# Prompt attention by key blocks, with the two heads of a pair side by side on halves of the array

## The chip, the cores and the metric

The kernel runs on one core of a Trainium2 chip. The metric is the device time of one launch, in microseconds. Engines are named as in the profile: PE (TensorE matmul), PEld (its weight load), DVE (VectorE), ACT (ScalarE), POOL (GpSimd), SP (SyncE, which issues the transfers). Each engine works through its own instructions in the order in which they are written; semaphores tie the engines together.

## The reference, cut to what matters

One step of a two-layer decoder for a prompt group (512 positions) and a sample group (8 x 4 positions). The second layer is a stick-breaking attention with 16 heads of 64 dimensions, and the change touches that layer for the prompt group:

```
def stick_breaking(q, k, v, bias, q_pos, k_pos):
...
        z = jnp.einsum('bqhd,bkhd->bhqk', qi.astype(jnp.float32), k32) * scale + bias32
        mask = (k_pos[None, :] < pi[:, None])[None, None]
        log_1mb = jnp.where(mask, jax.nn.log_sigmoid(-z), 0.0)
        after = lax.cumsum(log_1mb, axis=3, reverse=True) - log_1mb
        w = jnp.where(mask, jnp.exp(jax.nn.log_sigmoid(z) + after), 0.0)
        return jnp.einsum('bhqk,bkhd->bqhd', w, v32)
...
    q, gate = jnp.split(xn @ w_in, 2, axis=-1)
    o = stick_breaking(q.reshape(b_, t, N_HEADS, HEAD_DIM), k_all, v_all, bias, q_pos, k_pos)
    return (o.reshape(b_, t, E_B) * jax.nn.silu(gate)) @ w_out
```

With softplus(z) = max(z, 0) + ln(1 + exp(-|z|)), the weight of a key is exp(z minus the sum of softplus over this key and all later visible keys).

## The kernel before

Tokens lie along the free dimension, features along the partitions. A weight panel of 128 output columns (1024 x 128) is loaded to `raw`, scaled by POOL (`scale`, L681), split by ACT into a high part `w_hi` (L858) and by DVE into the rest `w_lo` (L1581), in a ring of 4 slots; the splitting runs 3 panels ahead of the products. `products` (L1172) multiplies 8 blocks `kt` of 128 input features, three products each, in two halves of 272 tokens: 6 matmuls for a block, 48 for a panel.

In the stage of the change 8 steps are taken, one for each pair of heads, and a ninth that closes. In step i the four panels of pair i (keys, values, queries, gate) are multiplied, and the attention of pair i-1 is done between them. The two heads of a pair lie on partitions 0 to 63 and 64 to 127 of `kt_t` (keys) and `qt_t` (queries). For each head the key blocks `kb` of 128 keys are taken from the last to the first; the block sees the queries from its own position on, so the widths `w` of the four blocks are 128, 256, 384 and 512 columns. Before the change the eight blocks `n` of a pair are taken one by one, four of head 0, then four of head 1, and for each block:

- `logits` (PE, L1341): keys times queries, 64 rows deep, into one of two banks `zb`; then a mask (L1344);
- `logs` (ACT, L1003 to L1009): |z|, exp(-|z|), ln(1+...), into `absz`;
- `relu_z` (DVE, L1811) and `softplus` (DVE, L1822 to L1825): max(z, 0), its sum with the logarithm, split in `soft_hi` and `soft_lo`;
- `after` (PE, L1357 and L1360): minus the sums over later keys, added to `zb`;
- `weights` (ACT, L1016): the exponential, into `wts`;
- `values` (PE, L1372): weights times values, into 64 of the 128 partitions of `ob`.

The order is written out by hand on each engine. On PE an iteration n is: `after(n-1)`, half a panel of products, `logits(n+1)`, `values(n-1)`. So block n has its logits at the end of iteration n-1, and its sums are wanted at the start of iteration n+1. On ACT an iteration is `logs(n)`, `weights(n-1)`, and for even n the split of a panel; on DVE it is `relu_z(n)`, for odd n the rest of that panel, then `softplus(n)`. DVE also takes the products out of the accumulators (L1869, L1873, L1879, L1885) and the transposed keys and values (L1844, L1845), and ends a pair with its output times the gate (`out_pair`, L1833), which ACT splits (`out_hi`, L1045). At a step's end ACT computes the SiLU of the gate (L1038, L1039), with a table load before and after.

Of the kernel before, what the change touches and what calls it, by code (L numbers as in the profile page):

```python
# [21 lines left out]
F32 = mybir.dt.float32  # L22
# [6 lines left out]
P = 128  # L29
# [43 lines left out]
def build(nc, x_prompt, x_sample, cache_k, cache_v, page_table, p_prompt, p_sample, g_norm, w_in_a, ln_v_g,  # L73
# [54 lines left out]
    with ExitStack() as ctx:  # L128
# [719 lines left out]
        def _(act):  # L848
# [147 lines left out]
            def logs(n, a):  # L996

                e, kb = n // QB, QB - 1 - n % QB
                w = (QB - kb) * P
                blk.step()  # L1000
                z = absz[:, n % 2, 0:w]
                wait_apart(act, z_full, blk.now())
                nc.scalar.activation(z, zb[n % 2][:, 0:w], ACT.Abs, bias=bias_of(a, e)).then_inc(act_step, 1)  # L1003
                ah.step()
                act.wait_ge(act_step, ah.now())
                nc.scalar.activation(z, z, ACT.Exp, scale=-1.0).then_inc(act_step, 1)
                ah.step()
                act.wait_ge(act_step, ah.now())
                nc.scalar.activation(z, z, ACT.Ln, bias=1.0).then_inc(log_done, 1)  # L1009

            def weights(n, a):
                e, kb = n // QB, QB - 1 - n % QB
                w = (QB - kb) * P
                wblk.step()
                wait_apart(act, after_done, wblk.now())
                nc.scalar.activation(wts[:, n % 2, 0:w], zb[n % 2][:, 0:w], ACT.Exp, bias=bias_of(a, e))\  # L1016
                    .then_inc(exp_done, 1)

            def pair_step(i, par, dense, att, prev):

                for n in range(2 * QB):
                    if att:
                        logs(n, i - 1)
                    if att and (n > 0 or prev):
                        weights((n - 1) % (2 * QB), i - 1 if n > 0 else i - 2)
                    if dense and n % 2 == 0:
                        split_next()
                    if n == 2 and prev:
                        opair.step()
                        out_hi(i - 2)  # L1030
                if att and not dense:
                    weights(2 * QB - 1, i - 1)
                    opair.step()
                    out_hi(i - 1)
                if dense:
                    accs.step(6)
                    act.wait_ge(acc_read, accs.now(2))
                    nc.scalar.activation(silu_g[:, par, :], gb_r[:, 0:TP], ACT.Silu)  # L1038
                    nc.scalar.activation(silu_s[:, sl(i), :].rearrange("p a t -> p (a t)"), gb_r[:, TP:T], ACT.Silu)\  # L1039
                        .then_inc(sg_ready, 1)  # L1040
                    exp_and_log()

# [5 lines left out]
            pair_step(0, 0, True, False, False)  # L1048
            pair_step(1, 1, True, True, False)
            with repeat(act, NP // 2 - 1, (panel, 8), (blk, 4 * QB), (wblk, 4 * QB), (ah, 8 * QB), (accs, 12),  # L1050
                        (opair, 2)) as m:
                pair_step(m * 2 + 2, 0, True, True, True)
                pair_step(m * 2 + 3, 1, True, True, True)
            nc.scalar.activation(qts_hi[:, :, :], qts[:, :, :], ACT.Copy).then_inc(q_split, 1)
            pair_step(NP, 0, False, True, True)
# [97 lines left out]
        def _(pe):  # L1153
# [181 lines left out]
            def logits(n, par):  # L1335
                e, kb = n // QB, QB - 1 - n % QB
                w = (QB - kb) * P
                if not (blk.reg is None and blk.now() < 2):
                    pe.wait_ge(exp_done, blk.now(-1))
                r = slice(e * DH, (e + 1) * DH)  # L1340
                pe.matmul(zb[n % 2][:, 0:w], kt_t[r, par, kb * P:(kb + 1) * P], qt_t[r, par, kb * P:TP],  # L1341
                          start=True, stop=False, skip_group_check=True)

                pe.matmul(zb[n % 2][:, 0:P], ident_b[:, :], unseen[:, :], start=False, stop=False,  # L1344
                          skip_group_check=True).then_inc(z_full, 1)
                blk.step()

            def after(n):

                e, kb = n // QB, QB - 1 - n % QB  # L1350
                w = (QB - kb) * P
                wblk.step()
                pe.wait_ge(soft_split, wblk.now())
                for soft in (soft_hi, soft_lo):
                    for later in range(QB - 1, kb, -1):
                        lw = (QB - later) * P
                        pe.matmul(zb[n % 2][:, w - lw:w], negones_r[:, :],  # L1357
                                  soft[:, e, soft_at(later):soft_at(later) + lw], start=False, stop=False,
                                  skip_group_check=True)
                    mm = pe.matmul(zb[n % 2][:, 0:w], negtri_r[:, :], soft[:, e, soft_at(kb):soft_at(kb) + w],  # L1360
                                   start=False, stop=soft is soft_lo, skip_group_check=True)
                mm.then_inc(after_done, 1)

            def values(n, par):
                e, kb = n // QB, QB - 1 - n % QB
                w = (QB - kb) * P
                pe.wait_ge(exp_done, wblk.now())
                if n == 0:
                    opair.step()
                    pe.wait_ge(o_read, opair.now())  # L1370
                r = slice(e * DH, (e + 1) * DH)
# [687 lines left out]
```

## Time and profile before

| what | value |
|---|---|
| median of 3 runs | 1262.05 us (1261.33 to 1263.62) |
| span of the profiled execution | 1259.1 us |
| PE busy | 1188.6 us (94%) |
| DVE, ACT, POOL busy | 663.6, 481.1, 431.2 us (53, 38, 34%) |
| granted TensorE clock, mean | 0.959 |
| share of PE in the chain that ended last | 86% |

The span runs from the first to the last instruction; the measured time has some 3 us more around it. Busy times are sums over the whole span, of stages with different limits. The stage of the change lies between about 550 and 933 us.

### The profile page before, as it was taken

The numbers are of one execution on the slowest core, as the hardware profiler recorded it, in microseconds if no ns is written. First come the engines' busy times: TensorE is split into PE (matmuls) and PEld (weight loads), VectorE is DVE, ScalarE is ACT, GpSimd is POOL, SyncE is SP. The second block draws the span as 40 slices with busy tenths as digits, with TensorE's granted clock in tenths as the row PEclk, the third lists the DMA queues.
The fourth block names the chain that finished last, engine by engine and source line by source line (L and its number), as shares of the span: only waits on it lengthen the run. The fifth ranks groups of instructions, "written<-read, shape, count | busy, mean of one in ns | idle before, by whom it ended". The sixth has DMA issues, their size and how long they took to land.

```text
span 1259.1 us, 21529 instructions
## 1 busy us (share of the span) xinstructions
PE 1188.6 (94%) x8078; PEld 1040.2 (83%) x8078; DVE 663.6 (53%) x902; ACT 481.1 (38%) x718; POOL 431.2 (34%) x273
## 2 busy tenths in 40 slices
PE   7899799999999897989999999999889999999797
PEld 6899699999999897988787787787546777679796
DVE  5655445444454444564576576655545656443444
ACT  5111244431334223234545555554544444412321
POOL 6422165422454145553111111100013635415542
PEclk9999899999999998999999999999778999979899
DMA  8222122332221422222122112220404566522201
GB/s 226 81 74 83 43 68 76 91 92 84 67 83 50 135 72 65 77 59 81 51 67 68 54 47 66 67 67 0 159 30 161 202 209 213 171 69 84 67 1 71
DMA packets 152867, 111.17 MB, mean 88 GB/s; under 512 B 4482, under 2 KB 138770, under 8 KB 152722
## 3 DMA queue, kind: packets, MB, share of 16 engines
q1 hardware_dynamic: 152818, 110.49, 29.2%
q8 instruction: 33, 0.54, 0.2%
q14 instruction: 16, 0.13, 0.0%
HBM read 103.53 MB, written 6.95 MB: 88 GB/s over the span
## 4 chain that ended last, share of the span: by engine, by line
PE 86%; DVE 6%; POOL 3%; ACT 2%; issue 2%; SPq 1%; DMA 0%; DVEq 0%; ACTq 0%; POOLq 0%
PE acc L1172 53%; PE zb L1341 4%; PE ob L1372 4%; PE ob L1447 4%; PE zb L1357 2%; PE acc L1431 2%; PE zb L1360 2%; PE zb L1484 2%; PE ob L1484 2%; PE acc L1325 2%; PE zb L1493 1%; PE zb L1295 1%; POOL sumsq L716 1%; POOL raw L681 1%; PE acc L1206 1%
## 5 line engine op out<-in xcount | busy, mean ns | idle before, releaser
L1172 PE MATMUL acc<-act_hi,w_hi 128*128 128x272 f32 x1904 | 403.8, 294 | 19.1 <-DVE gate L1788 10.6
L1172 PE MATMUL acc<-act_hi,w_lo 128*128 128x272 f32 x1904 | 398.0, 291 | 0.0
L1172 PE MATMUL acc<-act_lo,w_hi 128*128 128x272 f32 x1904 | 397.6, 291 | 0.0
L1172 PEld LDWEIGHTS acc<-act_hi,w_hi 128*128 128x128 f32 x1904 | 304.9, 192 | 25.6 <-issue 11.7
L1172 PEld LDWEIGHTS acc<-act_lo,w_hi 128*128 128x128 f32 x1904 | 303.9, 191 | 0.0
L1172 PEld LDWEIGHTS acc<-act_hi,w_lo 128*128 128x128 f32 x1904 | 302.6, 192 | 0.0
L681 POOL TENSOR_TENSOR raw<-raw,cols 128x1024 f32<-128x1024 f32 x96 | 194.4, 2035 | 295.2 <-DMA raw<-in_w_in_b_dram 115.3
L858 ACT ACTIVATE w_hi<-raw 128x1024 fp32r<-128x1024 f32 x120 | 126.5, 1055 | 224.6 <-PE acc L1172 144.0
L1581 DVE TENSOR_TENSOR w_lo<-raw,w_hi 128x1024 fp32r<-128x1024 f32 x120 | 167.9, 1400 | 68.5 <-ACT w_hi L858 68.0
L827 POOL TENSOR_TENSOR vp_lo<-vpage,vp_hi 128x2048 fp32r<-128x2048 f32 x16 | 72.8, 4553 | 61.8 <-ACT vp_hi L1115 61.8
L1811 DVE TENSOR_SCALAR relz<-zb,bias 128x128 f32<-128x128 f32 (+1 forms) x64 | 35.2, 549 | 93.2 <-ACT absz L1003 93.2
L1003 ACT ACTIVATE absz<-zb,bias 128x128 f32<-128x128 f32 (+1 forms) x64 | 33.7, 526 | 120.3 <-PE zb L1344 120.2
L757 POOL TENSOR_TENSOR u_r<-u_r,s_t 128x544 f32<-128x544 f32 x16 | 36.3, 2269 | 72.0 <-DVE s_t L1758 72.0
L1341 PE MATMUL zb<-qt_t,kt_t 64*128 64x128 f32 (+3 forms) x128 | 55.1, 512 | 5.6 <-ACT wts L1016 5.6
L1076 ACT ACTIVATE kp_hi<-acc 128x1024 fp32r<-128x1024 f32 x32 | 31.2, 1018 | 63.9 <-PE acc L1431 63.9
L1372 PE MATMUL ob<-wts,vb_nat 128*64 128x128 f32 (+3 forms) x128 | 51.4, 485 | 1.4 <-ACT wts L1016 1.4
L713 POOL TENSOR_TENSOR sq_a<-h 128x544 f32<-128x544 f32 x21 | 23.0, 1095 | 84.3 <-DVE h L1796 60.9
L1822 DVE TENSOR_TENSOR soft_hi<-relz,absz 128x128 fp32r<-128x128 f32 (+1 forms) x64 | 42.0, 657 | 10.1 <-ACT absz L1009 10.1
L1910 DVE TENSOR_TENSOR kp_lo<-acc,kp_hi 128x1024 fp32r<-128x1024 f32 x32 | 38.0, 1221 | 16.5 <-ACT kp_hi L1076 16.5
L938 ACT ACTIVATE g_r<-g_r 128x544 f32<-128x544 f32 x16 | 10.6, 662 | 94.3 <-DVE g_r L1764 94.3
L1606 DVE TENSOR_TENSOR act_lo<-s_t,act_hi 128x544 f32 x16 | 18.7, 1166 | 53.0 <-ACT act_hi L942 53.0
L974 ACT ACTIVATE gate<-gate 128x544 f32<-128x544 f32 x16 | 10.6, 659 | 85.5 <-DVE gate L1788 85.5
(251 smaller groups left out, 1620.2 us busy)
## 6 DMA issues: line engine op xcount, KB each, us to landing
raw<-in_w_in_a_dram SPq DMA_DIRECT2D x48, 512.0 KB, 3.8
kpage<-in_cache_k_dram SPq DMA_DIRECT2D x32, 512.0 KB, 4.7
vpage<-in_cache_v_dram SPq DMA_DIRECT2D x64, 256.0 KB, 3.2
raw<-in_w_out_a_dram SPq DMA_DIRECT2D x16, 512.0 KB, 3.9
raw<-in_w_ple_gate_dram SPq DMA_DIRECT2D x16, 512.0 KB, 3.9
raw<-in_w_kv_dram SPq DMA_DIRECT2D x16, 512.0 KB, 4.0
raw<-in_w_in_b_dram SPq DMA_DIRECT2D x16, 512.0 KB, 4.1
raw<-in_w_out_b_dram SPq DMA_DIRECT2D x8, 512.0 KB, 4.0
```

The lines of the kernel that those rows point to most:

```text
L681: pool.tensor_tensor(raw[:, s, :, :], raw[:, s, :, :], gain[:, :, None].to_broadcast([P, KT, P]), ALU.mult).then_inc(raw_scaled, 1)
L757: pool.tensor_tensor(u_r[:, :], u_r[:, :], s_t[:, :], ALU.mult).then_inc(us_done, 1)
L827: pool.tensor_tensor(vp_lo[:, :, cs], vpage[:, :, cs], vp_hi[:, :, cs].bitcast(F32), ALU.subtract)\
L858: nc.scalar.activation(w_hi[:, s, :, :], raw[:, s, :, :], ACT.Copy).then_inc(hi_made, 1)
L1172: mm = pe.matmul(t[:, c, 0:TH], wt[:, s, kt, :], xt[:, kt, c * TH:(c + 1) * TH], start=start and kt == kts[0] and wt is w_hi and xt is xh, ...
L1341: pe.matmul(zb[n % 2][:, 0:w], kt_t[r, par, kb * P:(kb + 1) * P], qt_t[r, par, kb * P:TP], start=True, stop=False, skip_group_check=True)
L1372: mm = pe.matmul(ob[par][r, kb * P:TP], vb_nat[:, par, kb, r], wts[:, n % 2, 0:w], start=kb == QB - 1, stop=kb == 0, skip_group_check=True)
L1447: mm = pe.matmul(ob[0][0:HQ, :], wt[:, cs], xt[:, hp, :], start=hp == 0 and wt is qz_hi and xt is kp_hi, stop=hp == NP - 1 and wt is qz_lo)
L1484: mm = pe.matmul(v_bank[c][0:HQ, :], wt[:, g, :], xt[:, g, cs], start=g == 0 and wt is ws_hi and xt is vp_hi, stop=g == PAGES - 1 and wt i ...
L1581: dve.tensor_tensor(w_lo[:, s, :, :], raw[:, s, :, :], w_hi[:, s, :, :].bitcast(F32), ALU.subtract)\
L1822: dve.tensor_tensor(soft_hi[:, e, a:a + w], r, z, ALU.add).then_inc(soft_done, 1)
L1910: dve.tensor_tensor(kp_lo[:, 2 * two:2 * two + 2, :], t[:, :, :], kp_hi[:, 2 * two:2 * two + 2, :].bitcast(F32), ALU.subtract)\
```

## The change

The loop over eight blocks of one head each becomes a loop over four key blocks j. In each, PE computes the logits of both heads one after the other, head 0 from partitions 0 to 63 into `zb[0]`, head 1 from partitions 64 to 127 into `zb[1]`, then both masks; then a first part of the products of panel j (4 + j of its 8 blocks), then `after` for both heads, then the rest of the panel, then `values` of both heads, one beside the other in `ob`. Block j is begun and ended in iteration j: the overlap of one block's chain with the next block's is gone, and so is the one of one pair with the next. ACT does |z| of both heads, the exponentials, the logarithms, then the panel's split, then both weights. DVE does both `relu_z`, the panel's rest, the transposed keys or values, then both softplus. `out_pair` and `out_hi` move from the third block of the next step to the end of their own. The amount of arithmetic is the same.

```diff
@@ ACT @@
+            def logs(j, a):
+
+                w = (j + 1) * P
+                z = [absz[:, e, 0:w] for e in range(2)]
+                for e in range(2):
+                    blk.step()
+                    wait_apart(act, z_full, blk.now())
+                    nc.scalar.activation(z[e], zb[e][:, 0:w], ACT.Abs, bias=bias_of(a, e)).then_inc(act_step, 1)
+                    ah.step()
+                for e in range(2):
+                    act.wait_ge(act_step, ah.now(e - 1))
+                    nc.scalar.activation(z[e], z[e], ACT.Exp, scale=-1.0).then_inc(act_step, 1)
+                ah.step(2)
+                for e in range(2):
+                    act.wait_ge(act_step, ah.now(e - 1))
+                    nc.scalar.activation(z[e], z[e], ACT.Ln, bias=1.0).then_inc(log_done, 1)
...
-            def pair_step(i, par, dense, att, prev):
-
-                for n in range(2 * QB):
+            def pair_step(i, par, dense, att):
+
+                for j in range(QB):
                     if att:
-                        logs(n, i - 1)
-                    if att and (n > 0 or prev):
-                        weights((n - 1) % (2 * QB), i - 1 if n > 0 else i - 2)
-                    if dense and n % 2 == 0:
+                        logs(j, i - 1)
+                    if dense:
                         split_next()
-                    if n == 2 and prev:
-                        opair.step()
-                        out_hi(i - 2)
...
+                    if att:
+                        weights(j, i - 1)
...
@@ PE @@
+            def logits(j, par):
+                kb = QB - 1 - j
+                w = (j + 1) * P
+                for e in range(2):
+                    if not (blk.reg is None and blk.now() < 2):
+                        pe.wait_ge(exp_done, blk.now(-1))
+                    blk.step()
+                    r = slice(e * DH, (e + 1) * DH)
+                    pe.matmul(zb[e][:, 0:w], kt_t[r, par, kb * P:(kb + 1) * P], qt_t[r, par, kb * P:TP],
+                              start=True, stop=False, skip_group_check=True)
+                for e in range(2):
+                    pe.matmul(zb[e][:, 0:P], ident_b[:, :], unseen[:, :], start=False, stop=False,
+                              skip_group_check=True).then_inc(z_full, 1)
...
+            def pair_step(par, dense, att, first=False):
+
+                for j in range(QB):
+                    if att:
+                        logits(j, 1 - par)
                     if dense:
+                        if j == 2:
+                            turn_tokens(kt_t[:, par, :])
+                        if j == 3:
+                            turn_tokens(vt_t[:, :])
                         s = panel.slot(SLOTS)
...
+                        pe.wait_ge(lo_made, panel.now(1))
+                        t = take_acc()
+                        cut = KT // 2 + j if att else KT // 2
+                        split = KT * 4 if first and j == 0 else None
+                        products(t, s, act_hi[1], act_lo[1], range(0, cut), True, False, split)
+                    if att:
+                        after(j)
+                    if dense:
+                        products(t, s, act_hi[1], act_lo[1], range(cut, KT), False, True, split,
+                                 KT - 1 if first and j == 0 else None).then_inc(panel_done, 1)
+                        panel.step()
+                    if att:
+                        values(j, 1 - par)
...
@@ DVE @@
+            def pair_step(i, par, dense, att, stored):
+
+                for j in range(QB):
+                    if dense and j > 0:
+                        evacuate(j - 1, i, par, att)
+                    if att:
+                        relu_z(j, i - 1)
+                    if dense:
                         split_next()
-                    if dense and n == 4:
+                    if dense and j == 2:
                         if stored is not None:
                             dve.wait_ge(kv_out[par], stored)
                         turned_pair(k_nat, ks_nat, i, par)
-                    if dense and n == 6:
+                    if dense and j == 3:
                         turned_pair(vb_nat, vs_nat, i, par)
                     if att:
-                        softplus(n)
-                    if n == 2 and prev:
-                        out_pair(i - 2, par)
...
+                        softplus(j)
+                if dense:
+                    evacuate(QB - 1, i, par, att)
+                if att:
                     out_pair(i - 1, 1 - par)
```

DVE in a step of the loop, the second block of a pair before the change (`relz`, `soft_hi` and `soft_lo` are those of `relu_z` and `softplus`; in brackets the semaphores waited for, `hi_made` is ACT's split of the panel):

```order
L1811 TENSOR_SCALAR relz<-zb,bias 128x256 [waits act_step]
L1580 ISA
L1581 TENSOR_TENSOR w_lo<-raw,w_hi 128x1024 [waits hi_made]
L1822 TENSOR_TENSOR soft_hi<-relz,absz 128x256 [waits log_done,rel_done]
L1823 TENSOR_TENSOR relz<-relz,absz 128x256
L1825 TENSOR_TENSOR soft_lo<-relz,soft_hi 128x256 [waits soft_done]
```

And the second key block after it:

```order
L1803 TENSOR_SCALAR relz<-zb,bias 128x256 [waits act_step]
L1802 REGISTER_ALU
L1803 TENSOR_SCALAR relz<-zb,bias 128x256 [waits act_step]
L1573 TENSOR_TENSOR w_lo<-raw,w_hi 128x1024 [waits hi_made]
L1811 REGISTER_ALU
L1814 TENSOR_TENSOR soft_hi<-relz,absz 128x256 [waits log_done,rel_done]
L1815 TENSOR_TENSOR relz<-relz,absz 128x256
L1816 REGISTER_ALU
L1817 TENSOR_TENSOR soft_lo<-relz,soft_hi 128x256 [waits soft_done]
L1811 REGISTER_ALU
L1814 TENSOR_TENSOR soft_hi<-relz,absz 128x256 [waits log_done,rel_done]
L1815 TENSOR_TENSOR relz<-relz,absz 128x256
```

The panel's rest `w_lo` stood ahead of one block's softplus in every second block; it stands ahead of both heads' softplus in every block now.

ACT at the same place before, the second and third block (`wts` is the weights' exponential):

```order
L1003 ACTIVATE absz<-zb,bias 128x256 [waits z_full,const_set]
L1005 REGISTER_ALU
L1006 ACTIVATE absz<-absz 128x256 [waits act_step]
L1008 REGISTER_ALU
L1009 ACTIVATE absz<-absz 128x256 [waits act_step]
L1016 ACTIVATE wts<-zb,bias 128x128 [waits after_done,const_set]
L328 REGISTER_ALU
L1003 ACTIVATE absz<-zb,bias 128x384 [waits z_full,const_set]
...
L1016 ACTIVATE wts<-zb,bias 128x256 [waits after_done,const_set]
L856 REGISTER_ALU
L858 ACTIVATE w_hi<-raw 128x1024 [waits panel_done,raw_scaled]
```

And after:

```order
L1003 ACTIVATE absz<-zb,bias 128x256 [waits z_full,const_set]
L1006 REGISTER_ALU
L1007 ACTIVATE absz<-absz 128x256 [waits act_step]
L1006 REGISTER_ALU
L1007 ACTIVATE absz<-absz 128x256 [waits act_step]
L1010 REGISTER_ALU
L1011 ACTIVATE absz<-absz 128x256 [waits act_step]
L1010 REGISTER_ALU
L1011 ACTIVATE absz<-absz 128x256 [waits act_step]
L856 REGISTER_ALU
L858 ACTIVATE w_hi<-raw 128x1024 [waits panel_done,raw_scaled]
L1018 ACTIVATE wts<-zb,bias 128x256 [waits after_done,const_set] x2
```

The split `w_hi` came after the weights of a block, a block ahead of the `w_lo` that waits for it; it comes after six operations on the logits now, in the same block as its `w_lo`.

PE before, from the end of half a panel to the next half (the first matmul of the next half is the last row):

```order
L1172 MATMUL acc<-act_hi_80,w_lo 128x272 x2
L1341 MATMUL zb<-qt_t,kt_t 128x256 [waits exp_done]
L1344 MATMUL zb<-unseen,ident_b 128x128
L1372 MATMUL ob<-wts,vb_nat 64x512 [waits exp_done]
L1353 REGISTER_ALU
L1360 MATMUL zb<-soft_hi,negtri_r 128x128 [waits soft_split]
L1360 MATMUL zb<-soft_lo,negtri_r 128x128
L1172 MATMUL acc<-act_hi_80,w_hi 128x272 x2
```

And after, the sums of both heads between two parts of a panel, and the end of that panel:

```order
L1170 MATMUL acc<-act_hi_80,w_lo 128x272 x2
L1353 REGISTER_ALU
L1360 MATMUL zb<-soft_hi,negtri_r 128x128 [waits soft_split]
L1360 MATMUL zb<-soft_lo,negtri_r 128x128
L1353 REGISTER_ALU
L1360 MATMUL zb<-soft_hi,negtri_r 128x128 [waits soft_split]
L1360 MATMUL zb<-soft_lo,negtri_r 128x128
...
L1373 MATMUL ob<-wts,vb_nat 64x128 [waits o_read]
L1373 MATMUL ob<-wts,vb_nat 64x128
L1341 MATMUL zb<-qt_t,kt_t 128x256 [waits exp_done] x2
L1344 MATMUL zb<-unseen,ident_b 128x128 x2
```

The next block's logits stood ahead of this block's values and sums; they stand behind both heads' values now, so that nothing of block j+1 is under way while block j is done.

## Rows read from the trace of the kernel before

**Rows 1.** The page: the span.

```profile
span 1259.1 us, 21529 instructions
```

**Rows 2.** Busy time by stretch: PE, PEld, DVE, ACT, POOL (instructions), granted clock, DMA.

```profile
565.00:568.30 3.30, 3.28 (x14) 3.30 (x15) 1.79 (x3) 0.00 (x0) 1.87 (x1) 0.50 0.81 231
...
623.00:889.00 266.00, 266.00 (x1685) 211.02 (x1686) 165.54 (x286) 138.13 (x246) 34.55 (x18) 1.00 0.19 55
```

**Rows 3.** Line L1885, once in each step: count, duration, first and last start.

```profile
L1885 DVE TENSOR_TENSOR gb_r<-acc,rinv x8: 724/725/725, 580.1 to 889.9; 128x544 f32<-128x544 f32 x8
```

**Rows 4.** Timeline, PE: start us, us, instruction, count [idle before <-releaser].

```profile
705.51 1.12 PE L1341 MATMUL zb<-qt_t,kt_t 64*128 64x512 f32 x2
706.56 0.23 PE L1344 MATMUL zb<-unseen,ident_b 128*128 128x128 bf16 x1
706.72 0.65 PE L1372 MATMUL ob<-wts,vb_nat 128*64 128x256 f32 x2
707.30 0.50 PE L1357 MATMUL zb<-soft_hi,negones_r 128*128 128x128 f32 x2
...
708.21 0.41 PE L1172 MATMUL acc<-act_hi,w_hi 128*128 128x272 f32 x2
708.46 0.41 PE L1172 MATMUL acc<-act_lo,w_hi 128*128 128x272 f32 x2
...
712.10 0.49 PE L1341 MATMUL zb<-qt_t,kt_t 64*128 64x128 f32 x2
712.51 0.23 PE L1344 MATMUL zb<-unseen,ident_b 128*128 128x128 bf16 x1
...
713.91 0.42 PE L1172 MATMUL acc<-act_hi,w_hi 128*128 128x272 f32 x2
...
717.80 1.07 PE L1372 MATMUL ob<-wts,vb_nat 128*64 128x512 f32 x2
718.81 0.33 PE L1360 MATMUL zb<-soft_hi,negtri_r 128*128 128x128 f32 x1
...
719.08 0.46 PE L1172 MATMUL acc<-act_hi,w_hi 128*128 128x272 f32 x2
```

**Rows 5.** Timeline, ACT, from the same blocks.

```profile
706.90 0.69 ACT L1003 ACTIVATE absz<-zb,bias 128x512 f32<-128x512 f32 x1 [2.73 <-PE zb L1344]
...
708.29 0.64 ACT L1009 ACTIVATE absz<-absz 128x512 f32<-128x512 f32 x1
...
712.17 0.63 ACT L1038 ACTIVATE silu_g<-gb_r 128x512 f32<-128x512 f32 x1 [1.48 <-DVE gb_r L1885]
712.71 0.21 ACT L1039 ACTIVATE silu_s<-gb_r 128x32 f32 x1
712.94 1.28 ACT L873 ACT_TABLE_LOAD   x1
714.24 0.37 ACT L1003 ACTIVATE absz<-zb,bias 128x128 f32<-128x128 f32 x1
```

**Rows 6.** Timeline, DVE: a panel's rest and one softplus of 512 columns.

```profile
708.29 1.22 DVE L1581 TENSOR_TENSOR w_lo<-raw,w_hi 128x1024 fp32r<-128x1024 f32 x1
709.42 0.69 DVE L1822 TENSOR_TENSOR soft_hi<-relz,absz 128x512 fp32r<-128x512 f32 x1
...
710.75 0.69 DVE L1825 TENSOR_TENSOR soft_lo<-relz,soft_hi 128x512 fp32r<-128x512 f32 x1
```

**Rows 7.** Timeline, DVE: the softplus of 128 columns.

```profile
910.28 0.29 DVE L1822 TENSOR_TENSOR soft_hi<-relz,absz 128x128 fp32r<-128x128 f32 x1 [0.40 <-ACT absz L1009]
```

**Rows 8.** Timeline, ACT: the split of a panel, in a later stage.

```profile
1150.15 1.06 ACT L858 ACTIVATE w_hi<-raw 128x1024 fp32r<-128x1024 f32 x1 [2.17 <-POOLq L679]
```

**Rows 9.** Timeline, DVE: the rest of the same panel.

```profile
1151.24 1.23 DVE L1581 TENSOR_TENSOR w_lo<-raw,w_hi 128x1024 fp32r<-128x1024 f32 x1 [2.37 <-ACT w_hi L858]
```

**Rows 10.** Timeline, PE: an idle stretch ahead of the transposed keys of the first pair.

```profile
563.16 0.66 PE L1206 MATMUL acc<-ident,kt_t 128*128 128x128 f32 x4 [3.02 <-DVE kt_t L1869]
```

**Rows 11.** Timeline, DVE: the output of the last pair.

```profile
932.49 0.69 DVE L1833 TENSOR_TENSOR o_s<-ob,silu_g 128x512 f32<-128x512 f32 x1 [5.16 <-PE ob L1372]
```

More of the change, by code:

```diff
@@ L994, in _ @@
             blk, wblk, opair, ah = Count(), Count(), Count(), Count()
[L996 to L1009, printed above, removed]
@@ L1022, in pair_step, with weights @@
+            def weights(j, a):
+                w = (j + 1) * P
+                for e in range(2):
+                    wblk.step()
+                    wait_apart(act, after_done, wblk.now())
+                    nc.scalar.activation(wts[:, e, 0:w], zb[e][:, 0:w], ACT.Exp, bias=bias_of(a, e))\
+                        .then_inc(exp_done, 1)
+            def pair_step(i, par, dense, att):
+                for j in range(QB):
                     if att:
-                        logs(n, i - 1)
@@ L1041, in pair_step @@
                     exp_and_log()
+                if att:
+                    opair.step()
+                    out_hi(i - 1)
             def out_hi(a):
@@ L1333, in _ @@
             wblk, opair = Count(), Count()
[L1335 to L1362, printed above, removed]
@@ new lines, in after @@
+            def after(j):
+                kb = QB - 1 - j
+                w = (j + 1) * P
+                for e in range(2):
+                    wblk.step()
+                    pe.wait_ge(soft_split, wblk.now())
+                    for soft in (soft_hi, soft_lo):
+                        for later in range(QB - 1, kb, -1):
+                            lw = (QB - later) * P
+                            pe.matmul(zb[e][:, w - lw:w], negones_r[:, :],
+                                      soft[:, e, soft_at(later):soft_at(later) + lw], start=False, stop=False,
+                                      skip_group_check=True)
+                        mm = pe.matmul(zb[e][:, 0:w], negtri_r[:, :], soft[:, e, soft_at(kb):soft_at(kb) + w],
+                                       start=False, stop=soft is soft_lo, skip_group_check=True)
+                    mm.then_inc(after_done, 1)
@@ L1374, in values @@
-                if n == 2 * QB - 1:
-                    mm.then_inc(o_full, 1)
-            def pair_step(par, dense, att, prev, first=False):
-                for n in range(2 * QB):
-                    if att and n == 0:
-                        logits(n, 1 - par)
-                    if att and (n > 0 or prev):
-                        after((n - 1) % (2 * QB))
+                for e in range(2):
+                    r = slice(e * DH, (e + 1) * DH)
+                    mm = pe.matmul(ob[par][r, kb * P:TP], vb_nat[:, par, kb, r], wts[:, e, 0:w],
+                                   start=kb == QB - 1, stop=kb == 0, skip_group_check=True)
@@ L1389, in pair_step @@
-                        half = range(KT // 2) if n % 2 == 0 else range(KT // 2, KT)
-                        mm = products(t, s, act_hi[1], act_lo[1], half, n % 2 == 0, n % 2 == 1,
-                                      KT * 4 if first and n < 2 else None, KT - 1 if first and n == 1 else None)
-                        if n % 2 == 1:
-                            mm.then_inc(panel_done, 1)
-                            panel.step()
-                    if att and n < 2 * QB - 1 and (n > 0 or prev):
-                        logits(n + 1, 1 - par)
```

154 lines of the change are left out of this document (61 added, 93 removed).

## The prediction

> **What bounds the kernel now.** I read the busy time of the stretch of six steady steps first: from 623 to 889 us PE is busy for all 266.00 us, at a granted clock of 1.00, while DVE has 165.54 and ACT 138.13 [rows 2]. So in this stage PE alone sets the pace; the chains on ACT and DVE are hidden, and hidden by the order of the work, not because they are short. The length of a step comes from a line that runs once in each: L1885 starts 8 times between 580.1 and 889.9, seven steps in 309.8 us, 44.3 us each [rows 3]. Then the timeline, for the price of each piece.
>
> **PE's pieces,** as the start of the next instruction less the start of the first [rows 4]. Logits of one head: 706.56 - 705.51 = 1.05 us at 512 columns, 0.41 at 128; on a line between, 0.41, 0.62, 0.84, 1.05. Mask: 0.16. Values: 707.30 - 706.72 = 0.58 at 256 and 1.01 at 512, on the same line 0.37, 0.58, 0.79, 1.01. Sums (`after`): 0.27 at 128, 0.91 at 384, and at 512 1.40 less the mask's 0.16, 1.24; 0.6 at 256. Products: 0.25 for two matmuls, 0.75 for a block `kt` of six.
>
> **ACT and DVE's pieces.** |z| takes 0.69 us at 512 columns and 0.37 at 128, the logarithm 0.64; the exponential is priced like it, 0.32 at 128. An operation that waits for nothing starts 0.1 before its forerunner ends (712.71 after 0.63 from 712.17) [rows 5]. The six operations on two heads then take twice the three less 0.6: 1.42 us at 128, 3.34 at 512, between them 2.06 and 2.70. A panel's split takes 1.06 on ACT [rows 8]; DVE starts the rest 0.03 after its end [rows 9] and is free for the next 1.13 later [rows 6]: 2.22 together. One softplus takes 2.02 at 512 (709.42 to 710.75 + 0.69) [rows 6]; at 128 three operations of 0.29 [rows 7], some 0.8; between, 1.21 and 1.61. The copies of transposed keys or values I price by the 512-column operation without its overlap, 0.6, and 0.2 for the small one.
>
> **The change, term by term.** The wait that is added: DVE's softplus stands behind `w_lo`, `w_lo` waits for ACT's `w_hi`, and `w_hi` stands behind all six operations. Counted from the start of head 0's |z|, head 0 is split at 1.42 + 2.22 + 0.80 = 4.4 us in block 0, 5.5 in block 1, and with the copies 7.3 and 8.4 in blocks 2 and 3. Head 1 follows a softplus later, less 0.1: at 5.1, 6.6, 8.8, 10.3. What covers it on PE, from the same moment (|z| starts 0.34 after the mask, rows 4 and 5 at 706.56 and 706.90 [rows 4, 5]; both masks are issued by then): the first part of the panel, 4 to 7 blocks of 0.75, 3.0, 3.75, 4.5, 5.25, and in the last two blocks a transposition of some 0.5 (four in 0.66, the next 0.17 before their end [rows 10]). So PE stands for 1.4, 1.7, 2.3 and 2.6 us ahead of head 0's sums, and for 0.4, 0.5, 0.6 and 0.7 ahead of head 1's: 10.2 us in a step. Behind the waiting instruction on PE stand the rest of the panel, the values and the next logits, and for these the next chain waits; nothing catches up.
>
> The step, from one block's |z| to the next: head 1's split, 0.03, its sums, the rest of the panel (3.0, 2.25, 1.5), two values, two logits of the next width, 0.34.
> Block 0: 5.14 + 0.03 + 0.27 + 3.0 + 0.74 + 1.24 + 0.34 = 10.8. Block 1: 6.60 + 0.03 + 0.6 + 2.25 + 1.16 + 1.68 + 0.34 = 12.7. Block 2: 8.84 + 0.03 + 0.91 + 1.5 + 1.58 + 2.10 + 0.34 = 15.3.
> After block 3 ACT is later than PE: 0.3 to the weights, 0.69 for them, a table load of 1.28, SiLU 0.54 + 0.23, a load of 1.28, then the output's split 0.54 ahead of the next |z| [rows 5], 4.9 with the gaps, where PE's own path (two values, two logits, 0.34) would take 4.2. Block 3: 10.30 + 0.03 + 1.24 + 4.9 = 16.5. Sum 55.2 us against 44.3.
>
> What is gained: the two heads' logits on two halves of the rows, their values on two halves of the columns. No row of before has such neighbours, so it is bounded from both sides: nothing, or the whole of one head's share. Between block 0 and block 3's end that share is 0.62 + 0.84 + 1.05 of logits and 0.37 + 0.58 + 0.79 of values, 4.2 us (the other 1.4 would only shorten PE's wait for ACT). I take half of it, 2.1: each logits and values is two matmuls in the trace (x2) [rows 4], head 0's second follows its first on the same half, and if they start in order only head 0's second and head 1's first run together, three lengths in place of four. The Trainium skill ("TensorE: Matmul & The Clock Gate", the part on packing small matmuls) says that matmuls on different row or column groups run at the same time, their starts some 4 ns apart, and in program order; no run here shows it yet. By its rule alone, without the x2, the whole 4.2 would come back.
>
> The clock: 3.02 us of idle PE were followed by a stretch at a granted clock of 0.50, 1.2 GHz in place of 2.4 [rows 2, 10]: at least the 3.30 us of that row, in which half the work, 1.65 us, is lost if PE sets the pace there. In steady steps of before there was no idle and no such stretch. Four waits in a step come near it, none reaches it alone. I take two in three to be followed by such a stretch and 60% of it to fall where PE sets the pace (in the cover it is free): 4 x 2/3 x 0.6 x 1.65 = 2.7 us. Bounds: nothing, and 4 x 1.65 = 6.6.
>
> A step: 55.2 - 2.1 + 2.7 = 55.8, 11.5 us more, seven times 81.
>
> The closing step has no panels. Before it takes 932.49 - 889.9 = 42.6 us [rows 3, 11]. After: 4.2 to the first |z|; the chains without 2.22 and copies, head 0's softplus behind its own logarithm, 2.9, 4.2, 5.5, 6.9 to head 1's split; sums, weights, values, logits as above, 3.4, 4.7, 5.9, 4.6. That is 42, less 2.8 for half the overlap, and more where the clock is low: PE's share in it, 13.5 us, could double, and I take half of that. 46 us, some 3 more.
>
> Together 84 us on the profiled execution's span of 1259.1 [rows 1], and as much on the measured median of 1262.05, which has 3 us more around it: 1346 us. Stages ahead and behind keep their instructions. Moving `out_pair` to its own step's end is counted in the 4.9; the stores and loads of SP keep four steps of lead and cost nothing.
>
> **The rivals.**
> The halves overlap in full: a step of 51.0 + 2.7, seven times 9.4, closing step 1: 1329 us. Against it stands the x2 [rows 4], for it that no row shows two neighbours wait for each other. It is what the rule of the Trainium skill named above would give.
> No overlap at all: 55.2 + 2.7, seven times 13.6, closing step 6: 1363 us. Different banks for the logits speak against it, the lack of any row for it.
> The clock falls at every wait and costs all of its 6.6: seven times 15.4 with half the overlap, closing step 10: 1380 us. For it the 0.50 after 3.02 us [rows 2, 10]; against it the waits are shorter.
> Not slower: `w_hi` would have to be ready when DVE comes to `w_lo`. Then `w_lo` runs beside ACT's six operations, the 2.22 leaves the chain, head 0 is split at about 2.9 us in block 0 and 6.0 in block 3, within 0.3 us of the cover, and what is left of the waits is head 1's 2.2 and ACT's 1.0 at the end. With half the overlap in all four blocks (2.8 saved) a step takes 44.7 us and the time stays at 1262 to 1265; with full overlap 41.8, 1245 us. It decides from 3.2 us saved on. Against it: DVE was idle for 2.37 us until ACT's split and started 0.03 us after its end [rows 8, 9], and in the new order the split is in the same block.
>
> **How the numbers follow.** Chances: the forecast 0.46, full overlap 0.22, no overlap 0.18, the low clock 0.10, not slower 0.04. The likeliest gives 1346. Ends: full overlap and no low clock, 7 x 6.7 - 6 = 41 us more, 1303; no overlap and the clock at its worst, 7 x 17.5 + 13 = 135 more, 1397. The range 1310 to 1388 leaves out the tails of both and the 0.04. A measurement of this kernel can tell about 0.2%, 2.5 us, from no change. Faster by more 0.03, within it 0.01, slower 0.96.
>
> **What would show it.** Right: a step of some 56 us in the starts of `gb_r`; idle PE of 1.4 to 2.6 us ahead of L1360 or L1357 released by `soft_lo`, four times in a step, and `w_lo` released by `w_hi` in each block; stretches of clock 0.50 in the loop. The logits' starts tell the overlap: head 1's first record beside head 0's second. Wrong: PE idle for less than 1 us at the sums, which would mean that the split or its rest is done earlier than the order says; or `w_lo` without a wait.

## The result, and the profile after

The changed kernel takes 1335.82 us (median of 4 runs, 1333.88 to 1338.23), the kernel before 1262.84 us on the same chip: a ratio of 1.0581, 95% interval 1.0555 to 1.0607. It is slower by 73 us. The forecast was 1346 us in a range of 1310 to 1388.

The page of the kernel after (span, two lines of busy time, the chain that ended last by engine), to be held against [rows 1]:

```profile
span 1335.9 us, 21622 instructions
...
PE 1179.8 (88%) x8078; PEld 1058.7 (79%) x8078; DVE 643.7 (48%) x902; ACT 467.6 (35%) x718; POOL 432.3 (32%) x273
...
PE 70%; DVE 11%; ACT 8%; issue 7%; POOL 2%; DVEq 0%; DMA 0%; ACTq 0%; POOLq 0%
```

PE is busy for nearly as long (1179.8 us for 1188.6) in a span that is 76.8 us longer; its share of the chain falls from 86 to 70%, and a quarter of the chain runs over DVE, ACT and issue. The line that runs once in each step is L1859 now, and the output of the last pair L1825 (groups of one line: count, duration, first and last start), which answer to [rows 3, 11]:

```profile
L1859 DVE TENSOR_TENSOR gb_r<-acc,rinv x8: 723/725/727, 581.1 to 967.3; 128x544 f32<-128x544 f32 x8
...
L1825 DVE TENSOR_TENSOR o_s<-ob,silu_g x1: 692/692/692, 1011.7 to 1011.7; 128x512 f32<-128x512 f32 x1
```

Seven steps take 386.2 us where they took 309.8, 55.2 each for 44.3; the closing step takes 44.4 where it took 42.6. That is 76.4 and 1.8 us: all of the difference lies in the stage of the change (the stages around it give 1.4 back).

Busy time by stretch (columns as in [rows 2]): the steady steps, then three stretches behind a wait of PE and one behind the shortest wait:

```profile
623.00:889.00 266.00, 213.18 (x1374) 183.08 (x1372) 122.56 (x233) 105.56 (x203) 36.32 (x18) 0.90 0.17 48
...
743.80:747.20 3.40, 3.35 (x12) 3.16 (x13) 0.00 (x0) 0.98 (x2) 1.75 (x1) 0.50 0.00 0
...
702.80:706.20 3.40, 3.40 (x17) 3.40 (x16) 0.00 (x0) 0.00 (x0) 1.67 (x1) 0.50 0.75 224
726.70:730.10 3.40, 3.40 (x14) 3.04 (x14) 1.09 (x3) 0.83 (x2) 1.87 (x1) 0.50 0.20 59
713.40:716.80 3.40, 3.01 (x23) 2.81 (x24) 0.90 (x3) 0.95 (x2) 0.42 (x1) 1.00 0.52 151
```

PE, busy for all 266.00 us before, is busy for 213.18. Three times in a step it works for some 3.4 us at a granted clock of 0.50 (1.2 GHz), behind the waits of blocks 0, 2 and 3; behind block 1's wait it stays at 1.00 here. Where PE waits, in one step (groups of PE from 692.9 to 747.7: count | busy, mean ns | idle before, releaser):

```profile
L1357 PE MATMUL zb<-soft_hi,negones_r 128*128 128x128 f32 (+2 forms) x12 | 3.7, 403 | 7.3 <-DVE soft_lo L1817 7.3
...
L1360 PE MATMUL zb<-soft_hi,negtri_r 128*128 128x128 f32 (+3 forms) x8 | 3.4, 419 | 3.5 <-DVE soft_lo L1817 3.5
```

All 10.8 us are at the first matmul of a head's sums and end with `soft_lo`. The same on PE's timeline: the end of block 3 and block 0, the waits ahead of head 0's sums in blocks 1 and 2, the logits of 512 columns, and the wait in block 3:

```profile
692.83 1.08 PE L1373 MATMUL ob<-wts,vb_nat 128*64 128x512 f32 x4
693.84 0.49 PE L1341 MATMUL zb<-qt_t,kt_t 64*128 64x128 f32 x4
694.27 0.29 PE L1344 MATMUL zb<-unseen,ident_b 128*128 128x128 bf16 x2
...
697.20 0.41 PE L1170 MATMUL acc<-act_hi,w_lo 128*128 128x272 f32 x2
700.79 0.33 PE L1360 MATMUL zb<-soft_hi,negtri_r 128*128 128x128 f32 x1 [3.18 <-DVE soft_lo L1817]
...
701.52 0.33 PE L1360 MATMUL zb<-soft_hi,negtri_r 128*128 128x128 f32 x1 [0.29 <-DVE soft_lo L1817]
...
713.26 0.33 PE L1357 MATMUL zb<-soft_hi,negones_r 128*128 128x128 f32 x1 [1.69 <-DVE soft_lo L1817]
...
726.35 0.50 PE L1357 MATMUL zb<-soft_hi,negones_r 128*128 128x128 f32 x2 [2.27 <-DVE soft_lo L1817]
...
732.21 1.13 PE L1341 MATMUL zb<-qt_t,kt_t 64*128 64x512 f32 x4
733.27 0.29 PE L1344 MATMUL zb<-unseen,ident_b 128*128 128x128 bf16 x2
...
741.92 0.67 PE L1357 MATMUL zb<-soft_hi,negones_r 128*128 128x128 f32 x3 [2.55 <-DVE soft_lo L1817]
```

The logits of both heads take 733.27 - 732.21 = 1.06 us, as long as those of one head before (1.05 [rows 4]); both values of 512 columns take 693.84 - 692.83 = 1.01, also one head's time. Taken one by one, the four records of the logits start at 732.21, 732.21, 732.74 and 732.75: head 1's first beside head 0's first.

DVE in block 1, from the panel's rest to the end of both softplus:

```profile
710.85 1.22 DVE L1573 TENSOR_TENSOR w_lo<-raw,w_hi 128x1024 fp32r<-128x1024 f32 x1 [1.66 <-ACT w_hi L858]
711.99 0.42 DVE L1814 TENSOR_TENSOR soft_hi<-relz,absz 128x256 fp32r<-128x256 f32 x1
...
713.91 0.42 DVE L1817 TENSOR_TENSOR soft_lo<-relz,soft_hi 128x256 fp32r<-128x256 f32 x1
```

And ACT, first at the boundary of two steps, then in block 1, then the starts of |z| in blocks 2 and 3:

```profile
692.51 1.28 ACT L1033 ACT_TABLE_LOAD   x1
...
694.58 1.28 ACT L873 ACT_TABLE_LOAD   x1
695.87 0.63 ACT L1043 ACTIVATE act_hi<-o_s 128x512 f32 x1
696.41 0.61 ACT L1003 ACTIVATE absz<-zb,bias 128x128 f32<-128x128 f32 x2
...
707.80 0.84 ACT L1003 ACTIVATE absz<-zb,bias 128x256 f32<-128x256 f32 x2 [5.36 <-PE zb L1344]
...
709.76 1.05 ACT L858 ACTIVATE w_hi<-raw 128x1024 fp32r<-128x1024 f32 x1
...
719.07 1.05 ACT L1003 ACTIVATE absz<-zb,bias 128x384 f32<-128x384 f32 x2 [3.37 <-PE zb L1344]
...
733.60 1.27 ACT L1003 ACTIVATE absz<-zb,bias 128x512 f32<-128x512 f32 x2 [3.17 <-PE zb L1344]
```

The chain is the one that the order says: |z| at 707.80, six operations, `w_hi` until 710.81, `w_lo` from 710.85, the softplus from 711.99. In block 0 |z| starts 2.14 us after the mask of 694.27, since ACT is at its table loads and `out_hi` until then.

### The profile page after: what moved, and what is told of

It reads as the page before. It is cut to its first block, busy times and chain, and to the rows that moved or that the text cites. A ratio compares the mean times of both kernels' runs of the same rounds, so it can differ in the third digit from the quotient of the medians.

```text
span 1335.9 us, 21622 instructions
## 1 busy us (share of the span) xinstructions
PE 1179.8 (88%) x8078; PEld 1058.7 (79%) x8078; DVE 643.7 (48%) x902; ACT 467.6 (35%) x718; POOL 432.3 (32%) x273
## 4 chain that ended last, share of the span: by engine, by line
PE 70%; DVE 11%; ACT 8%; issue 7%; POOL 2%; DVEq 0%; DMA 0%; ACTq 0%; POOLq 0%
PE acc L1170 43%; PE ob L1439 3%; PE zb L1357 3%; ACT w_hi L858 2%; PE acc L1423 2%; PE zb L1360 2%; PE zb L1476 2%; PE zb L1341 2%; PE ob L1476 2%; DVE soft_hi L1814 2%; DVE relz L1815 2%; PE acc L1323 1%; PE ob L1373 1%; ACT absz L1011 1%; DVE soft_lo L1817 1%
## 5 line engine op out<-in xcount | busy, mean ns | idle before, releaser
L1170 PE MATMUL acc<-act_hi,w_hi 128*128 128x272 f32 x1904 | 414.5, 300 | 18.6 <-DVE gate L1780 10.6
L1170 PE MATMUL acc<-act_lo,w_hi 128*128 128x272 f32 x1904 | 404.6, 295 | 0.0
L1170 PEld LDWEIGHTS acc<-act_hi,w_hi 128*128 128x128 f32 x1904 | 313.0, 197 | 25.4 <-issue 11.7
L1170 PEld LDWEIGHTS acc<-act_lo,w_hi 128*128 128x128 f32 x1904 | 311.9, 196 | 0.0
L1018 ACT ACTIVATE wts<-zb,bias 128x128 f32<-128x128 f32 (+3 forms) x64 | 33.8, 528 | 165.7 <-PE zb L1360 165.7
L1357 PE MATMUL zb<-soft_hi,negones_r 128*128 128x128 f32 (+2 forms) x96 | 31.8, 428 | 62.3 <-DVE soft_lo L1817 62.3
L1357 PEld LDWEIGHTS zb<-soft_hi,negones_r 128*128 128x128 f32 x96 | 20.9, 268 | 72.7 <-DVE soft_lo L1817 71.9
L1003 ACT ACTIVATE absz<-zb,bias 128x128 f32<-128x128 f32 (+3 forms) x64 | 30.2, 523 | 95.8 <-PE zb L1344 95.8
L1803 DVE TENSOR_SCALAR relz<-zb,bias 128x128 f32<-128x128 f32 (+3 forms) x64 | 32.2, 545 | 49.1 <-ACT absz L1003 49.1
L1360 PE MATMUL zb<-soft_hi,negtri_r 128*128 128x128 f32 (+3 forms) x64 | 28.6, 446 | 30.3 <-DVE soft_lo L1817 30.2
```

What stands on the lines that cost most here:

```text
L1018: nc.scalar.activation(wts[:, e, 0:w], zb[e][:, 0:w], ACT.Exp, bias=bias_of(a, e))\
L1170: mm = pe.matmul(t[:, c, 0:TH], wt[:, s, kt, :], xt[:, kt, c * TH:(c + 1) * TH], start=start and kt == kts[0] and wt is w_hi and xt is xh, ...
L1357: pe.matmul(zb[e][:, w - lw:w], negones_r[:, :], soft[:, e, soft_at(later):soft_at(later) + lw], start=False, stop=False, skip_group_check ...
L1360: mm = pe.matmul(zb[e][:, 0:w], negtri_r[:, :], soft[:, e, soft_at(kb):soft_at(kb) + w], start=False, stop=soft is soft_lo, skip_group_che ...
```

## The experiments

**The panel's rest behind the softplus.** DVE alone is changed: `split_next` moves behind both softplus of its block.

```diff
                     if att:
                         relu_z(j, i - 1)
-                    if dense:
-                        split_next()
...
                     if att:
                         softplus(j)
+                    if dense:
+                        split_next()
```

> One line of the changed kernel is moved: DVE makes the rest of a panel (w_lo) behind both softplus of the block, not ahead of them. Theory: the time is lost because head 0's softplus stands behind w_hi and w_lo (2.22 us in each of four blocks), and the four waits of PE bring the clock down. Without that, blocks 1 to 3 are covered, block 0 keeps some 1.4 us of wait (ACT's table loads), and a step takes about 40 us in place of 55: 1228 to 1236 us, no stretch of clock 0.50 in the steady steps but perhaps behind block 0. Rival 1: what costs is that no chain of one block runs beside the next block's any more; then the waits shrink by 2.2 us each at most and come back elsewhere (evacuations, late panels): 1255 to 1275 us. Rival 2: the order on DVE does not matter: 1336.

It takes 1240.63 us (1238.44 to 1245.3), 0.9842 of before [0.9814, 0.9869]: the move of one call takes away 95 us, more than the change had cost. Steps and PE's waits in one of them (groups, as above):

```profile
L1859 DVE TENSOR_TENSOR gb_r<-acc,rinv x8: 724/725/725, 582.3 to 871.6; 128x544 f32<-128x544 f32 x8
...
L1360 PE MATMUL zb<-soft_hi,negtri_r 128*128 128x128 f32 (+3 forms) x8 | 2.8, 348 | 2.0 <-DVE soft_lo L1817 2.0
```

A step takes 41.3 us (289.3 / 7); the 10.8 us of waits for `soft_lo` have become 2.0, all of it in block 0. The theory stands, some 5 us short of its range, and both rivals fall: the wait that it left to block 0, 1.4 us, is 1.7 ahead of head 0's sums and 0.3 ahead of head 1's, and the step is 1.3 us longer than the 40 that it named.

**The halves, each undone alone.** First the logits: both heads read partitions 0 to 63, so that head 1's scores are those of head 0.

```diff
-                    r = slice(e * DH, (e + 1) * DH)
+                    r = slice(0, DH)
```

> The changed kernel, but the logits of both heads are taken from partitions 0 to 63 (head 1's scores are head 0's; same instructions, same sizes). Theory: the two heads' logits run at the same time because they lie on different halves of the rows; on one half they follow each other, 0.62 + 0.84 + 1.05 us more on the path of a step, seven steps and the last: 20 us more than the changed kernel, 1356. Rival: the halves have no part in it, neighbours overlap anyhow or the records mislead: 1336.

It takes 1359.81 us, 1.0781 of before [1.0763, 1.0799]: 24 us more than the change. PE's timeline, the same logits as above:

```profile
736.62 1.98 PE L1341 MATMUL zb<-qt_t,kt_t 64*128 64x512 f32 x4
738.54 0.28 PE L1344 MATMUL zb<-unseen,ident_b 128*128 128x128 bf16 x2
```

1.92 us where they took 1.06 on two halves. So the gain of the halves is there. Not all of the 24 us are logits: a steady step takes 58.0 us, 3.3 more, and the logits themselves are 1.9 of that (0.43, 0.64 and 0.86 at 256, 384 and 512 columns). Block 1's wait and the stretch behind it (PE's timeline, busy time):

```profile
715.67 0.33 PE L1357 MATMUL zb<-soft_hi,negones_r 128*128 128x128 f32 x1 [1.69 <-DVE soft_lo L1817]
```

```profile
717.30:720.70 3.40, 3.40 (x18) 3.40 (x17) 0.00 (x0) 0.47 (x1) 1.90 (x1) 0.50 0.18 54
```

The wait is the same 1.69 us as in the changed kernel, where the clock stayed at 1.00 behind it; here it falls to 0.50, a fourth time in the step. So the length of a wait alone does not tell what the clock does behind it, and the 1.4 us of the step that the logits leave over are likely its fourth stretch at 0.50 (not priced by a run of its own).

Then the values: a block of the panel's products is put between head 0's and head 1's.

```diff
                     if att:
-                        values(j, 1 - par)
+                        values(j, 1 - par, 0)
+                        if dense:
+                            products(t, s, act_hi[1], act_lo[1], range(KT - 1, KT), False, True, split)\
+                                .then_inc(panel_done, 1)
+                        values(j, 1 - par, 1)
```

> The changed kernel, but the last of the panel's eight blocks stands between head 0's values and head 1's, so that they are no neighbours (same instructions). Theory: the values of two heads on different halves of the columns run at the same time; apart they cost 0.37 + 0.58 + 0.79 us more on the path of a step (the fourth is hidden behind ACT): 12 to 15 us more than the changed kernel, 1348 to 1351. Rival: no overlap of values to lose: 1336.

It takes 1365.06 us, 1.0817 of before [1.0799, 1.0835], 29 us more than the change: the right sign, but twice the size. Its steps take 57.5 to 61.5 us. The edit also lets each panel end behind head 0's values, which wait for the weights, and what hangs on the panel's end is late as well: ACT's SiLU waits for the gate's product in all eight steps, 18.2 us together, where it waited once, 5.6. The run can't price the values alone; that they overlap is read from the 1.01 us for both above.

**PE's waits filled.** 20, 14 and 16 matmuls that nobody reads stand ahead of the sums of blocks 0, 2 and 3.

```diff
+            def fill(j, par):
+                if j == 0:
+                    pe.wait_ge(o_read, opair.now(2))
+                for k in range((20, 0, 14, 16)[j]):
+                    pe.matmul(ob[par][:, 0:TH], negones_r[:, :], act_hi[1][:, k % KT, 0:TH], start=True, stop=True,
+                              skip_group_check=True)
...
+                    if att and dense:
+                        fill(j, par)
                     if att:
                         after(j)
```

> The changed kernel with matmuls that nobody reads (into the bank of the other pair's output) ahead of the sums of blocks 0, 2 and 3: 20, 14 and 16 of 272 columns, 2.5, 1.75 and 2.0 us where PE stands for 3.2, 2.3 and 2.6. Theory: some 3.8 us of a step are lost to the clock of 0.50 that follows these waits; with PE busy the clock stays and a step takes 51 us in place of 54.8: 1309 to 1314 us. Rival: the low clock costs nothing (it falls where PE waits anyhow), or the short rest of the wait still brings it down: 1336, or more where the filling outlasts the wait.

It takes 1311.01 us, 1.0392 of before [1.0374, 1.0409]: 25 us less than the change, by doing more. Busy time by stretch, and PE's groups in one step:

```profile
623.00:889.00 266.00, 238.37 (x1723) 204.57 (x1722) 132.89 (x251) 111.02 (x211) 36.31 (x18) 1.00 0.19 54
```

```profile
L1382 PE MATMUL ob<-act_hi,negones_r 128*128 128x272 f32 x50 | 6.8, 288 | 0.0
...
L1357 PE MATMUL zb<-soft_hi,negones_r 128*128 128x128 f32 (+2 forms) x12 | 3.0, 333 | 4.0 <-DVE soft_lo L1826 4.0
```

The granted clock is 1.00 in all of the stretch, 0.90 without the filling; a step takes 51.2 us for 54.7. The filling (6.8) and the waits that are left (4.0, and 1.3 at L1360) come to some 12 us, no less than the 10.8 of waits before, so the 3.5 us between the two steps can't come from shorter waits: they are what the low clock costs.

**Order mended, halves undone.** The first edit and both of the second together (head 1's scores are head 0's again).

> The order of e1 (the rest of the panel behind both softplus) with both halves undone as in the two e2 kernels: head 1's logits from head 0's partitions, one block of the panel between the two heads' values. Theory: the halves give back what the old order hid, up to 5.7 us a step; without them e1's step of 41.3 us becomes 41.3 + 2.9 + 2.8 = 47.0, and with the gate's panel that ends later some 47.5: 1282 to 1292 us, slower than before. Rival: e1 is faster than before because of its order alone: 1240 to 1250.

It takes 1278.26 us, 1.0105 of before [1.0073, 1.0137], 38 us more than the mended order alone. A step takes 46.0 us for 41.3, the closing one 4 us more; that is somewhat less than the theory had. The 4.7 us are an upper bound for the two halves: the second edit's side effect is in this run too (ACT's SiLU waits 16.6 us for the gate's product, for 5.6). As it stands the run is 1% above the kernel before. So the mended order gains nothing without the halves; whether it would lose by itself is not shown.

**ACT's split first.** The order of DVE stays as changed; on ACT `w_hi` goes ahead of the six operations.

```diff
-                    if att:
-                        logs(j, i - 1)
                     if dense:
                         split_next()
+                    if att:
+                        logs(j, i - 1)
```

> The changed kernel with ACT's split of the panel (w_hi) ahead of the six operations on the logits, DVE as in the changed kernel: the prediction's case in which w_hi is ready when DVE comes to w_lo. Theory: w_lo then runs beside ACT's logarithms and most of the 2.22 us leaves the chain; ACT is later by its split of 1.06 us at the first block: 1245 to 1256 us. Rival: what counts is that w_lo stands ahead of the softplus at all: at most the 1.06 us of the split is saved in each block, 4 x 7 x 1.06 = 30 us: 1300 to 1310.

It takes 1273.92 us, 1.0074 of before [1.0049, 1.0099], between the two expectations. ACT and PE at the start of block 0 (timelines), and the stretch behind (busy time):

```profile
722.49 0.63 ACT L1043 ACTIVATE act_hi<-o_s 128x512 f32 x1
723.03 1.04 ACT L858 ACTIVATE w_hi<-raw 128x1024 fp32r<-128x1024 f32 x1
723.98 0.60 ACT L1003 ACTIVATE absz<-zb,bias 128x128 f32<-128x128 f32 x2
```

```profile
720.60 0.28 PE L1344 MATMUL zb<-unseen,ident_b 128*128 128x128 bf16 x2
...
727.03 0.33 PE L1360 MATMUL zb<-soft_hi,negtri_r 128*128 128x128 f32 x1 [3.08 <-DVE soft_lo L1817]
```

```profile
727.30:730.70 3.40, 3.14 (x15) 2.97 (x15) 0.37 (x2) 0.73 (x2) 0.00 (x0) 0.50 0.89 258
```

In blocks 1 to 3 the waits fall to 0.5 us or less: there the theory holds. In block 0 the split comes behind the table loads and ahead of |z|, |z| starts 3.4 us after its mask, and PE stands for 3.08 us and runs at 0.50 behind it. So the split in the chain explains blocks 1 to 3, and the boundary of the steps on ACT is a cause of its own in block 0, where this edit adds the split itself, 0.95 us.

**More cover.** The first edit, and the first part of the panel ahead of the sums at least 6 of 8 blocks long.

```diff
-                        cut = KT // 2 + j if att else KT // 2
+                        cut = max(KT // 2 + 2, KT // 2 + j) if att else KT // 2
```

> e1 with another number: 6 of the panel's 8 blocks stand ahead of the sums in blocks 0 to 2 (4, 5 and 6 in e1), so 1.5 us more cover in block 0, where e1 still waits 1.84 us for soft_lo behind ACT's table loads. Theory: that wait and the low clock behind it are what is left: a step goes from 41.3 to about 39.3 us, 1224 to 1230 us. Rival: the wait only moves behind the sums (the weights are not ready for the values with 1.5 us of rest in place of 3.0): 1238 to 1242.

It takes 1232.79 us (1230.83 to 1234.28), 0.975 of before [0.9723, 0.9777]: faster than both kernels. A step takes 40.1 us (39.3 was the theory, and 1224 to 1230 us), and block 0's wait is 0.3 us ahead of each head's sums. Of the 1.8 us that PE still waits in the step from 701.5 the largest part, 0.8, is in block 1; there, on DVE and POOL (timelines of the two):

```profile
714.34 2.12 DVE L1815 TENSOR_TENSOR relz<-relz,absz 128x256 f32<-128x256 f32 x1
716.49 0.43 DVE L1817 TENSOR_TENSOR soft_lo<-relz,soft_hi 128x256 fp32r<-128x256 f32 x1
```

```profile
714.21 1.97 POOL L681 TENSOR_TENSOR raw<-raw,cols 128x1024 f32<-128x1024 f32 x1 [7.92 <-DMA raw<-in_w_in_b_dram]
```

**POOL's scaling made small.** The same kernel; in the attention stage POOL scales one of a panel's eight blocks, and the gains of the other seven are left out.

```diff
-                    pool.tensor_tensor(raw[:, s, :, :], raw[:, s, :, :], gain[:, :, None].to_broadcast([P, KT, P]),
-                                       ALU.mult).then_inc(raw_scaled, 1)
+                    n = 1 if small else KT
+                    pool.tensor_tensor(raw[:, s, 0:n, :], raw[:, s, 0:n, :], gain[:, 0:n, None].to_broadcast([P, n, P]),
+                                       ALU.mult).then_inc(raw_scaled, 1)
```

> e5_more_cover with POOL's scaling of the panels of the attention stage cut to the first of its eight input blocks, so that a panel's gain is left out of the other seven (128 columns in place of 1024 for each of POOL's operations there). In e5 one of DVE's subtractions in each block that starts while POOL scales a panel takes 1.4 to 2.1 us in place of 0.42 to 0.55, and PE then stands 1.3 us in a step. Theory: DVE is held by POOL there; POOL's operation becomes some 0.3 us, no DVE operation is longer than 0.8 us in a block, PE's idle time falls below 0.7 us in a step, and a step takes 39.6 to 40.2 us in place of 40.8: 1225 to 1229 us in place of 1232.8. Rival: the long DVE operations come from something else (ACT reading the same tiles): the step and the time stay as they are, 1232 to 1234.

It takes 1213.55 us, 0.9606 of before [0.9564, 0.9647]. The same two places:

```profile
700.98 0.62 DVE L1816 TENSOR_TENSOR relz<-relz,absz 128x256 f32<-128x256 f32 x1
```

```profile
700.86 0.46 POOL L682 TENSOR_TENSOR raw<-raw,cols 128x128 f32<-128x128 f32 x1 [9.14 <-DMA raw<-in_w_in_b_dram]
```

The rival falls: with POOL's operation short, DVE's is short. The gain is larger than expected, 19 us of span: the seven steps give 13.0 (267.9 for 280.9), and 6.3 come ahead of the first of them. There one of DVE's operations ahead of `kt_t` beside POOL, with POOL's scaling whole and then with it small (timelines):

```profile
556.46 2.30 DVE L1623 SCALAR_TENSOR_TENSOR sumsq<-sumsq,ms 128x544 f32<-128x544 f32 x1
```

```profile
552.09 8.43 POOL L681 TENSOR_TENSOR raw<-raw,cols 128x1024 f32<-128x1024 f32 x4
```

```profile
555.66 0.72 DVE L1624 SCALAR_TENSOR_TENSOR sumsq<-sumsq,ms 128x544 f32<-128x544 f32 x1
```

Three such operations in a row take 1.42, 2.30 and 2.30 us, and 0.72 to 0.73 each with POOL's short; the 3.02 us of idle PE of [rows 10], which wait for `kt_t`, are gone, and so is the stretch of 0.50 behind them.

## Why the prediction was right, and by how much its terms were off

**The cause is right.** The wait that was forecast, `w_lo` behind `w_hi` behind all six operations, is in every block, and moving `w_lo` alone behind the softplus gives back 95 us.

**The chain is right to 0.1 us.** From head 0's |z| to its split the step from 692.9 to 747.7 shows 4.3, 5.4, 7.2 and 8.3 us; the forecast was 4.4, 5.5, 7.3 and 8.4. Head 1's 5.1, 6.5, 8.8 and 10.2 stand against 5.1, 6.6, 8.8 and 10.3.

**The waits are right in sum, 10.8 us for 10.2, and ahead of head 0's sums in blocks 1 to 3:** 1.7, 2.3 and 2.6 as forecast. Block 0's was put at 1.4 and is 3.2; the forecast began its cover with |z|; but PE begins the panel at 694.36, ACT is free for |z| only at 696.41, and 1.2 of the cover's 3.0 us are left by then. In the sum of the step this was no error, since ACT's 4.9 us were counted there. The waits ahead of head 1's sums were put at 2.2 together and are 1.1; that the sum of all eight comes so close is luck.

**The overlap was mis-sized: 4.2 us in a step, not 2.1.** The step that failed is "if they start in order only head 0's second and head 1's first run together". The records show head 1's first beside head 0's first, and on one half the logits of both heads take 1.92 us for 1.06. The forecast gave a row (x2) more weight than it could bear: that one matmul shows as two records says nothing of neighbours on other rows. The Trainium skill ("TensorE: Matmul & The Clock Gate", packing small matmuls) has matmuls on different groups run at the same time; the trace agrees, with starts within 0.01 us at 732.21.

**The clock was mis-sized: 3.8 us, not 2.7.** With 4.2 us of overlap and no loss the four blocks come to 9.8, 11.3, 13.5 and 16.5 us; the trace has 11.4, 11.3, 14.5 and 17.7. So 1.6, 1.0 and 1.2 us are lost behind three waits, where two in three of four, with 60% of 1.65 each, had been assumed. That this is the clock's loss rests on the subtraction, on block 1, which has no loss and no low clock, and on the filling, which gave back 3.5.

55.2 - 4.2 + 3.8 = 54.8 us; the steady steps take 54.7. The two errors partly cancel (-2.1 and +1.1), and that is luck. Over seven steps, two of them somewhat longer, the forecast is 4 us too long, in the closing step (1.8 for 3) another 1; 2 us less pass behind the stage, and the profiled execution, 1337.68 us, lies 2 above the median. That is the most part of the 10 us between forecast and result.

**The rivals.** Full overlap, given 0.22, was right in its mechanism, and its 1329 us lie 7 below the result, by the clock: nearer than the forecast of half the overlap, 10 above. Not slower: it was said to follow if `w_hi` were ready when DVE comes. With `w_hi` made ready and the overlap full the time is 1274, not 1245. The waits of blocks 1 to 3 do go; what this rival had too small is block 0, where it counted 1.0 us for ACT's boundary: |z| comes 3.4 us after its mask, PE stands for 3.08 us, and a stretch at 0.50 follows. That way of making `w_hi` ready adds 0.95 us there, which the rival did not have, so it is not a clean test of its price.

## What to carry to other kernels

A chain that was hidden because it ran a block ahead is on the path as soon as the block ends where it begins; then each operation that an in-order engine does for something else inside the chain counts in full, and here moving it out was worth more (95 us) than the parallel work that the change was made for (at most 38). Price a wait twice: its length, and the work at the low clock behind it; here filling it gave 25 us, and putting more independent work ahead of it 8. When a cover is counted, take its start from the engine that gives it, not from the chain that it covers.

## What the runs showed of the hardware that was not expected

Two heads' matmuls on two halves of the array, each of two records, cost the time of one: 1.06 us for 1.92 at 512 columns.

The same wait of 1.69 us was followed by the full clock in the changed kernel and by 0.50 in the one with both logits on one half.

POOL holds up DVE. An addition of DVE with both operands in SBUF (the second operation of a softplus) that starts 0.13 us after POOL's 1.97 us operation takes 2.12 us, until 0.28 us after POOL's end; beside POOL's short operation it takes 0.62, again until 0.28 after POOL's end, and 0.42 to 0.43 alone. In the steady steps of the kernel before such delays lie under PE's work; ahead of the first step they do not. The Trainium skill ("SBUF — State Buffer", SBUF: two separate sides) has the two engines share one pair of ports, which the first to start holds for its whole instruction; the trace agrees for DVE behind POOL. That POOL's operation was the cause is shown by the last run, where DVE's operations are short.

What was not tried: moving the SiLU and its table loads off the boundary of the steps, which might take the rest of block 0's lateness away, and scaling the panels on another engine.
